# First decoder's layer norms on VectorE by token tile, mixer chunks reordered, layers unrolled

## What was changed

- The first decoder's norm runs token tile by token tile on VectorE. Gain and bias are applied per token row there (tables `tabg`, `tabb`), and the result goes straight to `res`, in halves of 512; GpSimd keeps only the power. TensorE turns `res` by halves as they arrive, ScalarE copies PSUM to `xh`, VectorE subtracts from PSUM for `xl`; `xf` is gone, and the next weight chunk's low part comes behind the split.
- The last two accumulations of a stage are merged into `finish`: both for token tile 0 first, then both for tile 1.
- The mixer's chunks are reordered (`cc ch cb pu` ahead of `ri rg`, all keys and values at the end), its output is accumulated in banks 0 to 3 and turned in 4 to 7; GpSimd's convolution and pooling steps are interleaved with the level spreads.
- The second decoder's RMS norm follows the same pattern: squares by halves, the gain from a table row, no `xf2`.
- All loops are unrolled, and one list of chunks (`plan`) runs over both decoders, so that loads and splits run on across layers and from one decoder to the next. `FILL` is empty, so what depends on `fill(...)` is not used.
- At the start the memory tokens are turned after the first pair of products.

```diff
+MIX = ["rf0", "rf1", "rq0", "rq1", "cc", "ch", "cb", "pu", "ri0", "ri1", "rg0", "rg1"]
+TAIL = [["k0", "k1", "k2", "k3", "v0", "v1"], ["k0", "k1", "k2", "k3", "v0", "v1"]]
+FILL = {}
...
-    seq += [(columns, a["w_in"], c) for c in (rf, rf + 256, rq, rq + 256)] + [key(0)]
-    seq += [(columns, a["w_in"], c) for c in (ri, ri + 256, rg, rg + 256, cc, ch, cb, pu)]
-    seq += [key(1), key(2), key(3), value(0), value(1)]
...
+            def finish(bank0, before, final, split=None):
+                for t in range(TT):
+                    rows = slice(t * P, (t + 1) * P)
+                    c, ah, al = before
+                    if t == 0:
+                        chunk_in(c)
+                    wh, wl = parts(c, 2)
+                    for k in range(2):
+                        for a, w in ((ah, wh), (ah, wl), (al, wh)):
+                            for half in range(2):
+                                last = nc.tensor.matmul(ps[:, bank0 + 2 * t + half, :], a[:, k, rows], w[:, k, half_cols(half)],
+                                                        start=False, stop=False)
+                    if t == 1:
+                        last.then_inc(chunk_done[c % SLOTS], 1)
+                    c, ah, al = final
+                    if t == 0:
+                        if split is not None:
+                            pe.wait_ge(split[0].sem, split[1])
+                        chunk_in(c)
+                    wh, wl = parts(c, 2)
+                    for half in range(2):
+                        passes = [(a, w, k) for k in range(2) for a, w in ((ah, wh), (ah, wl), (al, wh))]
+                        for n, (a, w, k) in enumerate(passes):
+                            last = nc.tensor.matmul(ps[:, bank0 + 2 * t + half, :], a[:, k, rows], w[:, k, half_cols(half)],
+                                                    start=False, stop=(n == len(passes) - 1))
+                        if (t, half) == (1, 1):
+                            last.then_inc(chunk_done[c % SLOTS], 1)
+                        else:
+                            last.then_inc(acc_ready.sem, 1)
...
+            def widen(r, bank0):                                  # ScalarE
+                for b in range(4):
+                    act.wait_ge(turned.sem, 4 * r + b + 1)
+                    nc.scalar.activation(xh[:, 2 * b:2 * b + 2, :], bank_pairs(bank0 + b), ACT.Copy).then_inc(x_hi.sem, 1)
+            def boundary(l, j, c):                                # ScalarE
+                high(c + 2)
+                high(c + 3)
+                widen(4 * l + j + 1, 4 - first_bank(j))
...
+            def narrow(r, bank0):                                 # VectorE
+                for b in range(4):
+                    tiles = slice(2 * b, 2 * b + 2)
+                    dve.wait_ge(x_hi.sem, 4 * r + b + 1)
+                    nc.vector.tensor_tensor(xl[:, tiles, :], bank_pairs(bank0 + b), xh[:, tiles, :].bitcast(F32), ALU.subtract)\
+                        .then_inc(x_ready.sem, 1)
+            def norm(l, j, c):                                    # VectorE
+                q, bank0 = 4 * l + j, first_bank(j)
+                dve.wait_ge(tables_in.sem, 32 * (q + 1))
+                for t in range(TT):
+                    for half in range(2):
...
+                        nc.vector.scalar_tensor_tensor(ybuf[:, t, cols], res[:, t, cols], ALPHA, ps[:, bank0 + 2 * t + half, :],
+                                                       ALU.mult, ALU.add).then_inc(added.sem, 1)
+                        dve.wait_ge(added.sem, 4 * q + 2 * t + half + 1)
+                        order.put(nc.vector.bn_stats(stat[:, t, half, :], ybuf[:, t, cols]))
                     hold()
                     order.put(nc.vector.bn_aggr(mv[:, t, :], stat[:, t, :, :].rearrange("p a b -> p (a b)")))
                     order.settle()
                     nc.vector.tensor_scalar_add(vare[:, t:t + 1], mv[:, t, 1:2], LN_EPS).then_inc(var_ready.sem, 1)
+                    order.put(nc.vector.scalar_tensor_tensor(ybuf[:, t, :], ybuf[:, t, :], mv[:, t, 0:1], tabg,
+                                                             ALU.subtract, ALU.mult))
+                    order.settle()
+                    dve.wait_ge(rstd_ready.sem, 2 * q + t + 1)
+                    for half in range(2):
+                        cols = half_cols(half)
+                        nc.vector.scalar_tensor_tensor(res[:, t, cols], ybuf[:, t, cols], rstd[:, t:t + 1], tabb[:, cols],
+                                                       ALU.mult, ALU.add).then_inc(normed.sem, 1)
+            def boundary(l, j, c):                                # VectorE
+                norm(l, j, c)
+                narrow(4 * l + j + 1, 4 - first_bank(j))
+                low(c + 2)
...
-                for t in range(TT):                               # GpSimd, norm
-                    pool.wait_ge(normed.sem, normed.nth(l, 2 * j + t + 1))
-                    order.put(nc.gpsimd.tensor_tensor(res[:, t, :], ybuf[:, t, :], tabg, ALU.mult))
-                    order.settle()
-                    nc.gpsimd.tensor_tensor(res[:, t, :], res[:, t, :], tabb, ALU.add).then_inc(residual_ready.sem, 1)
...
+                for n in range(1, 9):                             # GpSimd, mixer
+                    spread(l, n)
+                    if n == 4:
+                        conv_product(l)
+                    if n == 5:
+                        conv_lag(l, 1)
+                    if n == 6:
+                        conv_lag(l, 2)
+                    if n == 7:
+                        conv_gate(l)
+                        narrow_windows(l)
+                wide_windows(l)
...
+                    for half in range(2):                         # ScalarE, second decoder's rms
...
+                        order.put(nc.scalar.activation(junk[:, half_cols(half)], res[:, t, half_cols(half)], ACT.Square,
+                                                       scale=1.0 / 32, accum_out=sq[:, t, half:half + 1]))
...
-            with pe.Fori(0, DEPTH) as l:
-                ffn(l, A_FFN1, 0, (x_ready, -4))
-                norm_turn(l, 0)
+            for l in range(DEPTH):
+                ffn_a(l, 0)
+                fillers(l, 0)
+                turn(res, 0, 4 * l)
                 mixer(l)
```

More of the change, by code:

```diff
@@ L15, in build_program, with ffn_chunks, fill, plan @@
+def ffn_chunks(name):
+    out = []
+    for i in range(11):
+        out += [f"{name}g{i}", f"{name}u{i}"]
+        if i:
+            out.append(f"{name}d{i - 1}")
+    return out + [f"{name}d10"]
+MIX = ["rf0", "rf1", "rq0", "rq1", "cc", "ch", "cb", "pu", "ri0", "ri1", "rg0", "rg1"]
+TAIL = [["k0", "k1", "k2", "k3", "v0", "v1"], ["k0", "k1", "k2", "k3", "v0", "v1"]]
+FILL = {}
+def fill(l, j):
+    return FILL.get((l, j), [])
+def plan():
+    out = []
+    for l in range(2):
+        stages = [ffn_chunks("f"), MIX + TAIL[l] + ["o0", "o3", "o1", "o2"],
+                  ["cq0", "cq1", "cq2", "cq3", "v2", "v3", "co0", "co1", "co2", "co3"], ffn_chunks("s")]
+        for j, names in enumerate(stages):
+            out += [("a", l, n) for n in names]
+            out += [("a", *key) for key in fill(l, j)]
+    for l in range(2):
+        names = ["qc", "kc", "qa", "ka", "qb0", "qb1", "kvb", "va", "vc"] + [f"gate{n}" for n in range(12)]
+        names += ["pc", "pa", "pb0", "pb1", "out0", "out1", "out2", "out3"] + ffn_chunks("m")
+        out += [("b", l, n) for n in names]
+    return out
+def evictions():
+    out = []
+    for l in range(2):
+        out += fill(l, 0) + [(l, n) for n in MIX + TAIL[l]]
+        out += fill(l, 1) + [(l, n) for n in ["cq0", "cq1", "cq2", "cq3", "v2", "v3"]]
+        out += fill(l, 2) + fill(l, 3)
+    return out
 def build_program(nc, dram):
     from contextlib import ExitStack
-    import concourse.bass as bass
     from concourse import mybir
@@ L375, in build_program, with uses_to, chunk_wait, first_bank @@
         b_merge_ready = Signal("b_merge_ready", 4)
[L376 to L389, removed]
+        out_stored = Signal("out_stored", 0)
+        def uses_to(c):
+            return c // SLOTS + 1
+        def chunk_wait(eng, c):
+            eng.wait_ge(chunk_done[c % SLOTS], uses_to(c))
+        def first_bank(j):
+            return 0 if j == 1 else 4
+        def filled_before(l, f):
+            return fill(l, 2) if f else fill(l - 1, 3)
+        def ffn_banks(i, late):
+            if late:
+                return (3, 0) if i % 2 else (1, 2)
+            return 2 * (i % 2), 2 * (i % 2) + 1
+        def mixer_bank(l, n):
+            return (n + 1) % 4 if fill(l, 0) else n % 4
+        def query_bank(l, n):
+            return (n + 2) % 4 if fill(l, 1) else (n + 1) % 4
         def branch_bank(bank0, b):
@@ L427, in _ @@
+            for b in range(4):
+                t, half = b // 2, b % 2
+                sp.wait_ge(b_res_ready.sem, 4 * 3 + b + 1)
```

(139 more changed lines are left out.)

1472 lines of the change are left out of this document (645 added, 827 removed).

## The program it belongs to

```python
def layer_norm(x, g, b):
    mu = jnp.mean(x, axis=-1, keepdims=True)
    var = jnp.mean(jnp.square(x - mu), axis=-1, keepdims=True)
    return (x - mu) * lax.rsqrt(var + LN_EPS) * g + b

def swiglu(x, w_gate, w_up, w_down):
    return (jax.nn.silu(x @ w_gate) * (x @ w_up)) @ w_down

# first decoder, DEPTH = 2, ALPHA = (2 * DEPTH) ** 0.25, D_FF = 2816
for l in range(DEPTH):
    h = layer_norm(ALPHA * h + 0.5 * swiglu(h, ffn1_gate[l], ffn1_up[l], ffn1_down[l]), ln_g[l, 0], ln_b[l, 0])
    z = h @ w_in[l]
    cb, cc, ch, rq, rf, ri, rg, pu = jnp.split(z, split_at, axis=-1)
    y_conv = short_gated_conv(ch, cb, cc, conv_w[l])
    y_rec = hgrn2(rq, rf, ri, rg, lbs[l], rec_norm_g[l])
    y_pool = multiscale_pool(pu, pool_w[l], pool_scale[l])
    mix = jnp.concatenate([y_conv, y_rec, y_pool], axis=-1) @ w_out[l]
    h = layer_norm(ALPHA * h + mix, ln_g[l, 1], ln_b[l, 1])
    h = layer_norm(ALPHA * h + cross_attn(h, mem, ca_q[l], ca_k[l], ca_v[l], ca_o[l]), ln_g[l, 2], ln_b[l, 2])
    h = layer_norm(ALPHA * h + 0.5 * swiglu(h, ffn2_gate[l], ffn2_up[l], ffn2_down[l]), ln_g[l, 3], ln_b[l, 3])

# second decoder
for l in range(DEPTH):
    h = rms_norm(x, attn_norm[l])
    ...                                    # three attention branches, gates, w_out
    h = rms_norm(x, mlp_norm[l])
    u = causal_depthwise_conv(h @ w_up[l], conv_w[l], conv_b[l])
    gate_u, val_u = jnp.split(u, 2, axis=-1)
    x = x + (jax.nn.silu(gate_u) * val_u) @ w_down[l]
```

## The kernel as it stood

| | us |
|---|---|
| median of 3 runs | 2265.1 (2264.05 to 2268.37) |
| span of the profiled execution | 2263.6 |
| PE busy | 2106.8 (93%) |
| DVE busy | 1312.3 (58%) |
| ACT busy | 1014.3 (45%) |
| POOL busy | 287.5 (13%) |

### One profiled run, no edit

How to read it: one execution, slowest core, us unless ns; L and a number is a source line. 1 busy time by engine, 2 the same in 40 slices (tenths; PEclk the granted TensorE clock), 3 DMA queues, 4 the chain that set the end, 5 groups by cost and what they waited for, 6 DMA issues and landing times.

```text
span 2263.6 us, 36286 instructions
## 1 busy us (share of the span) xinstructions
PE 2106.8 (93%) x14608; PEld 1958.4 (87%) x14608; DVE 1312.3 (58%) x1273; ACT 1014.3 (45%) x1138; POOL 287.5 (13%) x201
## 2 busy tenths in 40 slices
PE   8997997979998997997979987999999989999999
PEld 7997996979988997996879977988899989888998
DVE  5446576464456446567464465445776644457665
ACT  4433534434334343544433435536455464454553
POOL 0002263020001002272020020300000003010000
PEclk9998998989998998998989998979999999899999
DMA  7553434345535553443345524413455444133553
GB/s 275 186 185 130 168 131 149 119 146 188 186 143 190 187 183 130 168 143 137 131 144 187 181 90 173 172 58 112 149 186 185 170 150 149 56 124 138 201 179 122
DMA packets 50574, 351.05 MB, mean 155 GB/s; under 512 B 5680, under 2 KB 6320, under 8 KB 9488
## 3 DMA queue, kind: packets, MB, share of 16 engines
q1 hardware_dynamic: 46928, 338.79, 42.4%
q0 software_dynamic: 2944, 10.18, 1.3%
q10 hardware_dynamic: 576, 0.35, 0.1%
HBM read 348.24 MB, written 1.05 MB: 154 GB/s over the span
## 4 chain that ended last, share of the span: by engine, by line
PE 64%; issue 27%; DVE 6%; POOL 1%; ACT 1%; DMA 0%; DVEq 0%; ACTq 0%; POOLq 0%; SPq 0%
PE ps L489 15%; PE ps L450 14%; PE ps L451 13%; PE ps L452 13%; DVE wlo L1217 1%; PE ps L465 1%; PE ps L466 1%; PE ps L464 1%; PE ps L480 1%; DVE xh L1252 1%; DVE xl L1254 1%; PE ps L559 1%; PE ps L636 1%; PE ps L656 1%; POOL rstd L1720 1%
## 5 line engine op out<-in xcount | busy, mean ns | idle before, releaser
L1217 DVE TENSOR_TENSOR wlo<-raw,whi 128x2048 fp32r<-128x2048 f32 x322 | 756.8, 2352 | 569.5 <-ACT whi L862 568.4
L450 PE MATMUL ps<-xh,whi 128*128 128x256 f32 x3168 | 918.9, 290 | 62.1 <-DVE xl L1254 53.4
L451 PE MATMUL ps<-xl,whi 128*128 128x256 f32 x3168 | 908.7, 287 | 0.0
L452 PE MATMUL ps<-xh,wlo 128*128 128x256 f32 x3168 | 908.0, 287 | 0.0
L862 ACT ACTIVATE whi<-raw 128x2048 fp32r<-128x2048 f32 x322 | 615.7, 1913 | 354.7 <-PE ps L489 195.2
L450 PEld LDWEIGHTS ps<-xh,whi 128*128 128x128 f32 x3168 | 622.1, 196 | 72.7 <-DVE xl L1254 56.2
L451 PEld LDWEIGHTS ps<-xl,whi 128*128 128x128 f32 x3168 | 621.5, 196 | 4.5 <-issue 2.4
L452 PEld LDWEIGHTS ps<-xh,wlo 128*128 128x128 f32 x3168 | 620.5, 196 | 0.0
L489 PE MATMUL ps<-whi,yh 128*128 128x512 f32 x576 | 179.0, 392 | 0.0
L489 PE MATMUL ps<-wlo,yh 128*128 128x512 f32 x576 | 177.9, 390 | 0.0
L489 PE MATMUL ps<-whi,yl 128*128 128x512 f32 x576 | 177.6, 389 | 0.0
(11 more groups left out here) (273 smaller groups left out, 2516.5 us busy)
## 6 DMA issues: line engine op xcount, KB each, us to landing
raw<-in_stream_a SPq DMA_DIRECT2D x196, 1024.0 KB, 4.7
raw<-in_stream_b SPq DMA_DIRECT2D x124, 1024.0 KB, 4.7
work<-in_ln_g POOLq DMA_DIRECT2D x8, 512.0 KB, 4.2
work<-in_ln_b POOLq DMA_DIRECT2D x8, 512.0 KB, 5.1
res<-in_x SPq DMA_DIRECT2D x1, 1024.0 KB, 5.4
work<-in_mem POOLq DMA_DIRECT2D x1, 1024.0 KB, 12.0
out<-res SPq DMA_DIRECT2D x2, 512.0 KB, 2.6
work<-in_con_b SPq DMA_DIRECT2D x1, 896.0 KB, 4.4
```

The source lines that it names most:

```text
L450: nc.tensor.matmul(out, wh[:, k, cols], ah[:, k, :], start=(k == 0), stop=False)
L451: nc.tensor.matmul(out, wh[:, k, cols], al[:, k, :], start=False, stop=False)
L452: last = nc.tensor.matmul(out, wl[:, k, cols], ah[:, k, :], start=False, stop=(k == KT - 1))
L1217: nc.vector.tensor_tensor(wlo[:, s, :], raw[:, s, :], whi[:, s, :].bitcast(F32), ALU.subtract)\
```

## A guess before measuring

The prediction took TensorE to bound the kernel inside stages, with open time between them. Seven boundaries 65, decoder opening 15 and second decoder's norms 7, less 8 lost, made 79 us saved: 2186 us, within 2166 to 2206.

## Measured

New time over old: 0.9683, so faster.

The changed kernel takes 2193.6 us (median of 4 runs, 2192.11 to 2196.34) where the kernel before takes 2265.2 us in the same session (2264.05 to 2268.37). The ratio is 0.9683, with a 95% interval of 0.9669 to 0.9697: 71.6 us or 3.2% faster. The prediction had 2186 us, within 2166 to 2206.

A forecast was written before the change was run, and what follows sets the result against it.

The forecast's parts named there:

- TensorE bounds the stages, the open time lies between them: Inside a stage: TensorE-bound, 185.86 of 186 us matmuls in the second feed-forward stage; open time between stages, 16.1 us at first norm.
- A step of 16.1 us becomes 6.8, 9.3 us saved at each of seven: From a stage's last accumulation to the next stage's first product: 9.3 us saved at each of seven boundaries, 65 in all.
- The failed term: Behind TensorE's last product: add, statistics and rest of tile 1's first half 2.0, variance 0.5, subtraction 1.2, half tile 0.7 us.
- The step between decoders, 15 us saved: Opening between the two decoders: put at 26 us before and 11 afterwards, 15 saved.
- The mixer, 3 us lost over both layers: Mixer's output normalisation: one product less to hide behind, 3 us lost over both layers.
- The second decoder, 7 saved and 5 lost: Three other norms save about 2.5 us each, 7 together; last hidden tile about 2.5 later in two convolution stages, 5 lost.
- It would be slower if the mixer's GpSimd chain or the unrolled code held TensorE up: Slower case: GpSimd chain interleaved with level decays, or unrolled code, delays TensorE over 79 us, say 2275 us; chance 0.03.
- The total of 79 us: Whole kernel: 65 + 15 + 7 - 8 = 79 us saved, giving 2186 us.

## Review

### Why the prediction was right

The main cause of the measured outcome is that VectorE and GpSimd no longer hold each other up in the step between stages. In the kernel before, GpSimd's gain and bias passes on the residual ran at the same time as VectorE's scaling, chunk split, cast and subtraction. The kernel before with one wait added, which only starts those passes after VectorE's split of the stream, took 2207.0 instead of 2264.3 us: 57.3 us, 80% of the 71.6 us that the whole change brought. It had won 62.6 us by the start of the first decoder's last stage (1155.34 to 1092.75), where the change had won 53.4.

So in the seven steps the rewritten norm and the tile order are worth no more than that one wait. Together the steps took 112.4 us before, 54.8 with the wait added and 56.8 in the changed kernel. What the change has over the wait is the step between the decoders, 12.3 us where the kernel with the wait took 29.6. The shares of the parts don't add up, as each was measured beside the others.

The rows of the kernel before show how VectorE and GpSimd exclude each other. VectorE's and GpSimd's timelines at the first norm:

```profile
211.35 4.44 DVE L1217 TENSOR_TENSOR wlo<-raw,whi 128x2048 fp32r<-128x2048 f32 x1
215.71 2.57 DVE L1252 CAST xh<-work 128x512 fp32r<-128x512 f32 x1
218.31 2.71 DVE L1254 TENSOR_TENSOR xl<-work,xh 128x512 fp32r<-128x512 f32 x1
...
210.96 2.68 POOL L1726 TENSOR_TENSOR res<-res,work 128x1024 f32<-128x1024 f32 x1
213.60 4.39 POOL L1724 TENSOR_TENSOR res<-work 128x1024 f32<-128x1024 f32 x1
218.07 2.40 POOL L1726 TENSOR_TENSOR res<-res,work 128x1024 f32<-128x1024 f32 x1
```

GpSimd's pass ends at 213.64; VectorE's chunk split, begun at 211.35, ends at 215.79, 2.15 us after the pass (alone it takes 2.29). GpSimd's next pass, begun at 213.60, ends at 217.99, 2.2 us behind that split (alone it takes 2.34). The cast ends at 218.28, 0.3 us after that pass (alone it takes 0.42), and the subtraction at 221.02, 0.55 us after the last pass. The operations alternate whole. The page "SBUF — State Buffer" of the Trainium skill, section "SBUF: two separate sides", says that VectorE and GpSimd share a pair of ports under an exclusive lock held for a full instruction, and that VectorE needs it in a two-port mode, or with two inputs from SBUF against a GpSimd instruction that reads SBUF. By that rule these rows and the added wait agree, and so does the subtraction that reads PSUM in the new norm, which kept 0.64 us with GpSimd beside it.

Point by point:

- **TensorE bounds the stages, the open time lies between them.** Right. Inside a feed-forward stage little changed: from first product to last the three that follow a norm took 188.8, 188.8 and 188.9 us before and 188.9, 187.6 and 187.5 after.
- **A step of 16.1 us becomes 6.8, 9.3 us saved at each of seven.** The mechanism held, the size missed. The step is 8.8 us behind a feed-forward stage and 7.6 behind the mixer and cross attention, so 55.6 us were saved at the seven and not 65. The failed term is what VectorE still has to do behind the last product. The sum put 4.4 us there for the rest of tile 1's norm; it is 7.2 (204.77 to 212.00). The sum took tile 1's first half as nearly done by then. But a tile keeps VectorE for 6.3 us, more than the 5.5 us by which tile 0 is ahead, so VectorE reaches tile 1 only at 205.66. What comes behind that, turn, copy and split, took 1.6 us where the sum had 2.4. Each tile's 6.3 us hold a wait of 0.53 us for GpSimd's power, which takes 1.52 us when VectorE's table operation runs beside it and 0.55 us in the second decoder, where none does. The collision was moved to a small place, not removed.
- **The new norm's length.** The prediction had the new durations, but drew nothing from them: on VectorE alone the norm is longer than it was undisturbed, 1.27 + 1.41 us for a tile in place of 0.82. The order of the tiles pays for that. With the old order of the last two accumulations the changed kernel took 2207.7 us, 14.1 more, which is no faster than the old norm with the one wait added (2207.0).
- **The step between decoders, 15 us saved.** It was put at 26 us and measured 30.3 (1344.25 to 1374.58); after, it is 12.3 (1289.46 to 1301.76), 18 us less. TensorE's last wait in that step, for the second decoder's normalised values, before and after:

```profile
1367.64 3.67 PE L499 MATMUL ps<-con,work 128*128 128x128 f32 x16 [14.97 <-DVE work L1488]
1297.40 1.97 PE L523 MATMUL ps<-con,work 128*128 128x128 f32 x8 [7.95 <-DVE work L1470]
```

Here the change does what the added wait did not: the residual is ready at once, the useless turn and split behind the last norm are gone, and the next decoder's chunks are requested earlier (before, its first load is issued at 1355.25, 11 us behind the last accumulation). No run took these three apart.

- **The mixer, 3 us lost over both layers.** The cause was not the one forecast, and the loss is twice as large. The prediction expected a wait at the output's normalisation; there is none. From first product to last the two mixers took 153.2 and 153.4 us before and 156.2 and 156.7 after, 6.3 lost. TensorE's only wait inside a mixer is now 6.44 us, for a copy of scores (2.30 before). With the first key chunk back in its old place the wait was 3.19 us and the kernel took 2188.1 us; with GpSimd's convolution steps behind the levels the wait was 5.0 us. The larger cause is the chunk's missing lead, the smaller one GpSimd's steps.
- **The second decoder, 7 saved and 5 lost.** The saving came out: the three norms' steps went from 7.1, 9.6 and 7.1 to 5.3 us each, 7.9 saved. The loss was larger. TensorE waits 2.36 us for the last hidden tile in each convolution stage, as forecast, but the two stages took 192.2 and 192.1 us from first product to last instead of 188.2 and 188.5, 7.7 lost in place of 5; with the old order of the last accumulations they took 188.2 and 187.7. That about cancels the saving. What makes the decoder 3.4 us longer lies in the first layer's attention, 244.6 instead of 240.5 us. The change need not be its cause: the kernel before with the wait added has the second decoder untouched, and took 246.7 us there. In the middle of that attention the granted clock was 0.84 before and 0.79 after.
- **It would be slower if the mixer's GpSimd chain or the unrolled code held TensorE up.** Neither did by more than the mixers' 6.3 us: no other new wait inside a stage is longer than the hidden tile's and the one of 5.0 us at the start. The loops were unrolled in every run with the changed norm, so what unrolling does by itself is open.
- **Faster products, not in the prediction.** In the first decoder TensorE was busy 1229.9 instead of 1243.5 us. Of these 13.6 us, 3.9 are the useless turn that is gone, the rest is the same products done faster. With the wait alone, and every matmul still in place, it was busy 1234.8 us. Over each of the two cross attention stages and the step behind it the granted clock was 0.90 before and 0.97 after. Without the steps, the six first-decoder stages that are not mixers took 5.5 us less in all. That the shorter steps are the cause is read from these figures; no run held everything else still.

The total of 79 us lies close to what was measured partly by luck, because misses cancelled. Between the two profiled executions 69.4 us were saved. Against the forecast the seven steps were 9.4 us short, the mixers 3.3, the convolution stages 2.7 and the second decoder's attention 4.2. The step between the decoders was 3.0 us better, the second decoder's norms 0.9, the first decoder's other stages 5.5, for which the forecast had no term, and the kernel's end 0.6.

### What to carry to other kernels

When an operation on VectorE takes two or three microseconds longer than its like elsewhere, look at what GpSimd runs at that moment before shortening the chain; here one wait that put GpSimd's non-urgent work behind VectorE's urgent work won 57.3 us, where a rewrite of the whole step won 71.6. Moving a single operation out of such a collision can win nothing that can be measured: with the weight chunk's split put behind the stream's split the kernel took 2262.4 for 2264.3 us, as the next operation collided instead and the chunk came too late for one stage. And a chunk moved from the head of a stage to its tail is also the lead that another engine's chain lived on.

### What the runs showed of the hardware

- A GpSimd pass and a VectorE operation with its operands in SBUF were not slowed in proportion but finished one after the other. With a whole pass of some 2.4 us ahead of it, the scaling took 2.83 for 0.82 us, the split 4.44 for 2.29, the cast 2.57 for 0.42, the subtraction 2.71 for 0.69: each about 2 us more whatever its length. A cast begun when a pass had only 0.4 us left took 0.65 instead of 0.42 us.
- It works in both directions: GpSimd's power of 128x1 took 1.52 us beside a VectorE operation of 1.27 us, and 0.55 us without.
- A VectorE subtraction with one operand in PSUM kept its 0.64 us beside GpSimd work that stretched its neighbours.
- Behind a shorter step TensorE's clock was higher. Behind the mixer the granted clock was 0.79 in the 11.7 us that followed the old step and 0.90 in the 11.8 us that followed the new one, so some of the products in either stretch ran at 1.2 GHz. The length of one wait alone does not decide it: at the first norm eight transposes took 1.97 us in the kernel before and 1.10 us in the kernel with the added wait, both after a wait of 3.2 us.

```profile
390.27:402.00 11.73, 11.73 (x80) 11.73 (x81) 6.47 (x8) 2.40 (x2) 1.14 (x2) 0.79 0.53 180
```

```profile
377.20:389.00 11.80, 11.63 (x89) 11.66 (x90) 8.47 (x7) 3.17 (x4) 0.00 (x0) 0.90 0.74 267
```

The first is the window of the kernel before, the second that of the kernel after; the clock is the number after GpSimd's busy time.
